# Gated heads of a two-layer fp32 step: matmuls in tiles of 64x128, 32x64 and 64x32, outputs by tokens, norms along rows

**Profile.** How to read it: one execution, slowest core, us unless ns; L and a number is a source line. 1 busy time by engine, 2 the same in 40 slices (tenths; PEclk the granted TensorE clock), 3 DMA queues, 4 the chain that set the end, 5 groups by cost and what they waited for, 6 DMA issues and landing times.

```text
span 1230.3 us, 23529 instructions
## 1 busy us (share of the span) xinstructions
PE 1190.3 (97%) x8108; PEld 1146.0 (93%) x8108; DVE 652.7 (53%) x1251; ACT 580.7 (47%) x964; POOL 764.5 (62%) x592
## 2 busy tenths in 40 slices
PE   5999999999999999999999999999999999999995
PEld 4897899999999999999989879999999999999995
DVE  5355367763776652255162643867468565405533
ACT  6574334443446664344355633443443566524532
POOL 3664546554777777777775554555557767777772
PEclk9999999999999999999999999999999999999998
DMA  7754534443544445444566554434444444444451
GB/s 267 255 186 156 172 123 156 140 123 103 189 138 150 142 152 154 146 146 153 159 210 203 189 194 148 153 109 123 140 129 146 148 143 151 146 148 153 149 152 57
DMA packets 53207, 190.72 MB, mean 155 GB/s; under 512 B 6032, under 2 KB 7312, under 8 KB 52880
## 3 DMA queue, kind: packets, MB, share of 16 engines
q1 hardware_dynamic: 43632, 159.15, 41.4%
q10 hardware_dynamic: 9504, 30.56, 6.6%
HBM read 181.15 MB, written 8.53 MB: 154 GB/s over the span
## 4 chain that ended last, share of the span: by engine, by line
PE 88%; DVE 6%; DMA 2%; issue 2%; ACT 1%; POOL 1%; SPq 0%; DVEq 0%; ACTq 0%; POOLq 0%
PE bank L1070 44%; PE bank L1101 28%; PE bank L1112 6%; DMA raw<-w 2%; PE bank L1306 1%; PE bank L1283 1%; PE bank L1327 1%; PE bank L1324 1%; DVE arena L679 1%; DVE arena L769 1%; POOL wlo L251 1%; DVE arena L946 1%; PE bank L1195 1%; PE bank L1184 1%; ACT whi L286 1%
## 5 line engine op out<-in xcount | busy, mean ns | idle before, releaser
L251 POOL TENSOR_TENSOR wlo<-raw,whi 128x512 fp32r<-128x512 f32 x588 | 764.3, 1321 | 446.9 <-PE bank L1101 233.9
L286 ACT ACTIVATE whi<-raw 128x1024 fp32r<-128x1024 f32 x294 | 310.7, 1057 | 287.6 <-PE bank L1070 167.1
L1101 PE MATMUL bank<-oh,whi 128*128 128x320 f32 x848 | 269.9, 318 | 3.8 <-DVE arena L964 2.1
L1101 PE MATMUL bank<-ol,whi 128*128 128x320 f32 x848 | 264.7, 312 | 0.0
L1101 PE MATMUL bank<-oh,wlo 128*128 128x320 f32 x848 | 264.6, 312 | 0.0
L1070 PE MATMUL bank<-hh,whi 128*128 128x320 f32 x832 | 257.8, 310 | 0.4 <-DVE hl L956 0.4
L1070 PE MATMUL bank<-hl,whi 128*128 128x320 f32 x832 | 257.1, 309 | 0.0
L1070 PE MATMUL bank<-hh,wlo 128*128 128x320 f32 x832 | 257.1, 309 | 0.0
L1101 PEld LDWEIGHTS bank<-oh,whi 128*128 128x128 f32 x848 | 161.8, 191 | 9.4 <-issue 3.7
L1101 PEld LDWEIGHTS bank<-ol,whi 128*128 128x128 f32 x848 | 161.7, 191 | 0.3
L1101 PEld LDWEIGHTS bank<-oh,wlo 128*128 128x128 f32 x848 | 161.5, 190 | 0.0
(11 more groups left out here) (195 smaller groups left out, 1536.2 us busy)
## 6 DMA issues: line engine op xcount, KB each, us to landing
raw<-w SPq DMA_DIRECT2D x296, 512.0 KB, 3.6
arena<-cache_k ACTq DMA_DIRECT2D x16, 512.0 KB, 5.9
arena<-cache_v ACTq DMA_DIRECT2D x16, 512.0 KB, 5.2
arena<-st_in ACTq DMA_DIRECT2D x8, 512.0 KB, 5.6
sst_out<-arena ACTq DMA_DIRECT2D x8, 512.0 KB, 3.2
con<-consts SPq DMA_DIRECT2D x1, 1288.0 KB, 13.6
x<-x_in SPq DMA_DIRECT2D x2, 640.0 KB, 10.6
arena<-mem_in SPq DMA_DIRECT2D x2, 512.0 KB, 6.5
```

What stands on the lines that cost most here:

```text
L251: i = pool.tensor_tensor(out=wlo[:, s % 2, h], in0=raw[:, s, h], in1=whi[:, s, h].bitcast(f32), op=ALU.subtract)
L286: nc.scalar.activation(whi[:, s, :], raw[:, s, :], ACT.Copy).then_inc(hi_ready, 1)
L1101: r = MM(o, a, b[:, k, 0:n], start=k == 0 and i == 0, stop=k == KT_ - 1 and i == 2, skip_group_check=True)
```

**Starting point.**

| what | before |
|---|---|
| measured, median of 3 | 1232.63 us |
| the profiled execution, its span | 1232.07 us, 1230.3 us |
| TensorE (PE) busy, granted clock | 97% of the span, 0.99 |
| GpSimd (POOL), VectorE (DVE), ScalarE (ACT) busy | 62%, 53%, 47% |
| TensorE idle ahead of the first group of units (L1130) | 9.9 us |
| one unit after another in the gated stage (start of sigmoid to start of sigmoid, no heads' work between) | 3.52 us |
| TensorE busy, scores L1295 (256 columns, x32) and L1297 (128, x16) | 8.2 us, 3.1 us |
| sample part of the outputs, L1321 (x32) | 4.5 us |
| mean L1352 (512 columns, x8), L1353 (128, x8) | 4.1 us, 1.5 us |
| sum of squares L1357 (512 columns, x16), L1358 (128, x16) | 8.3 us, 3.1 us |
| VectorE, prompt states L906: one 64x128 update | 348 ns, 14 in a row take 5.29 us |
| VectorE, 320 columns from PSUM (L964); ScalarE, 320 columns (L532), a table load | 484 ns; 0.44 us, 1.28 us |

**Computes.**

```python
def step(S, inp):
    qc, kc, vc, lc = inp
    b = jnp.cumsum(lc, axis=1)
    b_last = b[:, -1]
    q_dec = qc * jnp.exp(b)
    k_dec = kc * jnp.exp(-b)
    k_end = kc * jnp.exp(b_last[:, None] - b)
    scores = jnp.where(causal, jnp.einsum('bthk,bshk->bhts', q_dec, k_dec), 0.0)
    o = jnp.einsum('bthk,bhkv->bthv', q_dec, S) + jnp.einsum('bhts,bshv->bthv', scores, vc)
    S = jnp.exp(b_last)[..., None] * S + jnp.einsum('bshk,bshv->bhkv', k_end, vc)
    return S, o
...
o_gla = rms_norm(o_gla, g) * jax.nn.silu(gr)
o_ret = head_group_norm(o_ret, g) * jax.nn.silu(rg)   # also takes the mean away
merged = gate0 * (o_gla @ w_br_gla) + gate1 * (o_ret @ w_br_ret) + gate2 * (o_xa @ w_br_xa)
```

**Modification.** The heads' matmuls no longer multiply zeros. Scores take one head's 64 rows (64x128 tiles), the two heads in two banks. Chunk updates take the chunk's own 32 rows and the head's 64 columns (32x64 tiles), 16 for 8; sample updates likewise over two halves of four samples, and come after the outputs. Outputs are made with tokens on partitions: the part inside chunks as 128x128, the states' part in 64x32 tiles (14 for 7, and 16 for 8 for the samples). The norms go along the row: VectorE takes the mean away in pairs 2 and 3, ScalarE squares with a sum along the row and takes the root of six columns, VectorE inverts these and multiplies. After the seventh unit six 128x128 transposes turn the normed rows back. The masking of keys by chunk, the centring matmul, the matmul with ones and the reciprocals of 512 and 128 columns go; states are updated in 128 rows instead of twice 64.

```diff
...
-        qz = sb("qz", [P, 2, T])
+        qp = sb("qp", [P, 320])
...
+        o_s = ar(4864)
         S = at(o_s, NCH, P)
         s0 = at(o_s + 1024, 2, 8, P)
-        kTm = at(o_s + 3072, 2, 8 * DK)
-        kTc = at(o_s + 4736, 2, NCH * DK)
-        scm = at(o_s + 4096, 2 * T)
+        kTm = at(o_s + 3072, 4, P)
+        scm = at(o_s + 4096, 2, 3 * P)
...
+        on, gsq = at(o_gn, 2, 3 * P), at(o_ke, 2, 3 * P)
+        o_sum, o_ss = sml[:, 64:70].rearrange("p (e a) -> p e a", e=2), sml[:, 56:62]
...
@@ -540,33 +541,38 @@
                     u = U_SIL + 8 * p
                     gated(u)
                     gated(u + 1)
-                    act.wait_ge(s_ready, lv * 8 + 2 * p + 2)
+                    act.wait_ge(s_ready, lv * 4 + p + 1)
                     act.dma_start(pst_out[lv, p], S[:, NCH - 1, :]).then_inc(out_s["pst"], 16)
                     gated(u + 2)
                     gated(u + 3)
-                    act.wait_ge(o_done, lv * 4 + p + 1)
-                    for j in range(2):
+
+                    def o_rms(p):
+
                         if p < 2:
-                            nc.scalar.activation(gsq[:, PART[j]], C[j][:, 0:2 * (SEQ, NS)[j]], ACT.Square).then_inc(gsq_ready, 1)
+                            act.wait_ge(o_done, lv * 4 + p + 1)
                         else:
-                            nc.scalar.activation(osb[:, PART[j]], C[j][:, 0:2 * (SEQ, NS)[j]], ACT.Copy).then_inc(osb_ready, 1)
+                            act.wait_ge(oc_ready, lv * 4 + 2 * (p - 1))
+                        for e in range(2):
+                            for a in range(3):
+                                src = (C[e] if p < 2 else on[:, e])[:, a * P:(a + 1) * P]
+                                nc.scalar.activation(gsq[:, e, a * P:(a + 1) * P], src, ACT.Square,
+                                                     accum_out=o_ss[:, 3 * e + a:3 * e + a + 1]).then_inc(osq_ready, 1)
+                        act.wait_ge(osq_ready, lv * 24 + 6 * p + 6)
+                        nc.scalar.activation(o_ss, o_ss, ACT.Sqrt, scale=1.0 / DV, bias=zp[:, 0:1] if p < 2 else zp[:, 1:2]).then_inc(osr_ready, 1)
+
+                    if p < 2:
+                        o_rms(p)
                     gated(u + 4)
...
-                        act.wait_ge(xc_done, lv * 2 + p - 1)
-                        for j in range(2):
-                            nc.scalar.activation(gsq[:, PART[j]], C[j][:, 0:2 * (SEQ, NS)[j]], ACT.Square).then_inc(gsq_ready, 1)
+                        o_rms(p)
...
+                    act.wait_ge(snew, lv * 4 + p + 1)
                     act.dma_start(sst_out[lv, p], s0[:, p % 2]).then_inc(out_s[f"sst{p % 2}"], 16)
                     gated(u + 6)
+                    for e in range(2):
+                        act.wait_ge(of_ready, lv * 8 + 2 * p + e + 1)
+                        nc.scalar.activation(hh[:, 2 * p + e, :], C[e][:, 0:T], ACT.Copy).then_inc(ohr, 1)
...
                 def query_operands(p):
 
                     dve.wait_ge(qd_ready, lv * 4 + p + 1)
-                    for e in range(2):
...
+                    V.tensor_copy(qp[:, :].rearrange("p (a r c) -> p a r c", a=2, r=4)[:, :, :, 0:8],
+                                  qd[:, p, SEQ:T].rearrange("p (a r t) -> p a r t", a=2, r=4)).then_inc(qp_ready, 1)
+
+                def batch_keys(p):
 
                     dve.wait_ge(kt_ready, lv * 4 + p + 1)
-                    for e in range(2):
-                        for a in range(2):
-                            V.tensor_tensor(out=kTc[:, e, 4 * a * DK:4 * (a + 1) * DK].rearrange("p (c k) -> p c k", k=DK),
-                                            in0=masked(kT[:, p, a, e * DK:(e + 1) * DK], 4),
...
+                    V.tensor_tensor(out=kTm[64:128, :, :],
+                                    in0=kT[64:128, p, 2, :].rearrange("p (o k) -> p o k", o=1).to_broadcast([64, 4, P]),
+                                    in1=con[64:128, K_BM:K_BM + 4].rearrange("p (b o) -> p b o", o=1).to_broadcast([64, 4, P]),
+                                    op=ALU.mult).then_inc(ktm_ready, 1)
...
                     if p:
                         dve.wait_ge(out_s["pst"], lv * 64 + p * 16)
                     for c in range(NCH):
-                        for e in range(2):
...
-                                i = V.scalar_tensor_tensor(out=S[rows_, c, :], in0=S[rows_, c - 1, :], scalar=dec, in1=update_of(B, c, e),
...
+                        update = B[c % 4][:, c // 4 * P:(c // 4 + 1) * P]
+                        dec = sml[:, 40 + 8 * p + c:41 + 8 * p + c] if p < 2 else con[:, K_DE + 2 * (p - 2):K_DE + 2 * (p - 2) + 1]
+                        if c == 0:
+                            i = V.tensor_copy(S[:, 0, :], update)
+                        else:
+                            i = V.scalar_tensor_tensor(out=S[:, c, :], in0=S[:, c - 1, :], scalar=dec, in1=update, op0=ALU.mult, op1=ALU.add)
+                        if c < NCH - 1:
+                            link(i)
+                        else:
+                            i.then_inc(s_ready, 1)
...
                     for e in range(2):
-                        V.copy_predicated(scm[:, e * SEQ:(e + 1) * SEQ], mask[:, 0:SEQ], C[0][:, e * SEQ:(e + 1) * SEQ]).then_inc(scm_ready, 1)
-                        V.copy_predicated(scm[:, 2 * SEQ + e * NS:2 * SEQ + (e + 1) * NS], mask[:, SEQ:T],
-                                          C[1][:, e * NS:(e + 1) * NS]).then_inc(scm_ready, 1)
+                        V.copy_predicated(scm[:, e, 0:T], mask, C[e][:, 0:T]).then_inc(scm_ready, 1)
...
+                    dve.wait_ge(o_done, lv * 4 + p + 1)
+                    if p >= 2:
+                        for e in range(2):
+                            link(V.tensor_reduce(out=o_sum[:, e], in_=tiles_of(C[e][:, 0:3 * P]), axis=AX.X, op=ALU.add))
+                            V.scalar_tensor_tensor(out=tiles_of(on[:, e]), in0=per_tile(o_sum[:, e]), scalar=-1.0 / DV, in1=tiles_of(C[e][:, 0:3 * P]),
+                                                   op0=ALU.mult, op1=ALU.add).then_inc(oc_ready, 1)
                     if p < 3:
-                        chunk_keys(p + 1)
+                        query_operands(p + 1)
                     dve.wait_ge(us_done, lv * 4 + p + 1)
+                    for b in range(DEC_BATCH):
+                        dec = zdec[:, p, b:b + 1] if p < 2 else con[:, K_DE + 2 * (p - 2) + 1:K_DE + 2 * (p - 2) + 2]
+                        i = V.scalar_tensor_tensor(out=s0[:, p % 2, b, :], in0=s0[:, p % 2, b, :], scalar=dec,
+                                                   in1=B[2 + b // 4][:, b % 4 * P:(b % 4 + 1) * P], op0=ALU.mult, op1=ALU.add)
+                    i.then_inc(snew, 1)
+                    if p == 0:
...
+                    dve.wait_ge(osr_ready, lv * 4 + p + 1)
+                    link(V.reciprocal(o_ss, o_ss))
+                    for e in range(2):
+                        V.tensor_tensor(out=tiles_of(on[:, e]), in0=tiles_of((C[e] if p < 2 else on[:, e])[:, 0:3 * P]), in1=per_tile(o_ss[:, 3 * e:3 * e + 3]),
+                                        op=ALU.mult).then_inc(on_ready, 1)
...
                         batch_keys(p + 1)
...
-                    for j in range(2):
-                        dve.wait_ge(gsr_ready, lv * 8 + 2 * p + j + 1)
-                        link(V.reciprocal(gri[:, PART[j]], gri[:, PART[j]]))
...
-                                        op=ALU.mult).then_inc(of_ready, 1)
...
+                    for e in range(2):
+                        dve.wait_ge(ot_done, lv * 8 + 2 * p + e + 1)
+                        V.tensor_tensor(out=C[e][:, 0:T], in0=C[e][:, 0:T], in1=sil[:, 2 * p + e, :], op=ALU.mult).then_inc(of_ready, 1)
...
+                    for e in range(2):
+                        dve.wait_ge(ohr, lv * 8 + 2 * p + e + 1)
+                        V.tensor_tensor(out=hl[:, 2 * p + e, :], in0=C[e][:, 0:T], in1=hh[:, 2 * p + e, :].bitcast(f32),
                                         op=ALU.subtract).then_inc(olr, 1)
...
@@ -1276,94 +1254,91 @@
 
                 def chunk_updates(p):
 
-                    pe.wait_ge(ktc_ready, lv * 16 + 4 * p + 4)
-                    for i in range(NCH):
-                        j, e = i // 2, i % 2
-                        h = 2 * (p % 2) + e
-                        r = MM(B[j // 2][:, (j % 2 * 2 + e) * P:(j % 2 * 2 + e + 1) * P], kTc[:, e, j * P:(j + 1) * P],
-                               vt[:, p // 2, j // 2, h * P:(h + 1) * P], start=True, stop=True, skip_group_check=True)
+                    for c in range(NCH):
+                        r0 = c % 4 * CHUNK
+                        for e in range(2):
+                            h = 2 * (p % 2) + e
+                            r = MM(B[c % 4][64 * e:64 * e + 64, c // 4 * P:(c // 4 + 1) * P], kT[r0:r0 + CHUNK, p, c // 4, e * DK:(e + 1) * DK],
+                                   vt[r0:r0 + CHUNK, p // 2, c // 4, h * P:(h + 1) * P], start=True, stop=True, skip_group_check=True)
```

(128 more changed lines are left out.)

56 lines of the change are left out of this document (6 added, 50 removed).

**Outcome.** New time over old: 0.964, so faster.

The kernel after takes 1188.61 us (median of 4 runs, 1187.29 to 1189.01) against 1232.87 us before (4 runs, 1231.08 to 1234.46): a ratio of 0.964, 95% interval 0.9623 to 0.9656, or 44.3 us less. The profiled execution has a span of 1187.2 us against 1230.3.

A forecast was written before the change was run, and what follows sets the result against it. TensorE was taken to bound the kernel. The heads' matmuls were to fall from 101.6 to 56 us, 46 us less, with 5 us given back for switches and waits: 1192 us, range 1180 to 1211.

The forecast's parts named there:

- TensorE bounds the kernel: Heads' matmuls: TensorE, busy 97% of the span with no idle ahead of them, sets the time; work off VectorE gains nothing.
- An instruction of the four groups in 32x64 and 64x32 tiles at 31 ns, in rows as in columns: Updates, chunk outputs, sample outputs, sample updates: 31 ns an instruction, known for column groups, assumed for rows; 31 us in all.
- Scores, inside chunks, transposes: Heads' other matmuls after: 96 scores at 61 ns, 6 us; 96 inside chunks at 131, 12.6; 48 transposes at 137, 6.6.
- The sum of busy times before and after: Heads' matmul groups on TensorE: 101.6 us before, 56 us after, so 46 us less.
- 5 us given back for switches of tile shape and for waits on the normed rows: Between tile shapes, and at the turned rows of pairs 2 and 3: switches and short waits take back 5 us.

**Why the prediction was right.**

The forecast was 1192 us, 41 us less; measured were 1188.6 us, 44.3 less. The direction, the bound and the cause held. That the sum came within 4 us is partly luck: the gain on the heads' work was put 8 us too high, 5 us were taken off for another reason, and 4.8 us of clock were missing.

**Main cause.** TensorE sets the time, and small plain-fp32 matmuls on different positions of its array run side by side. In wall time the heads' own work on TensorE fell from 85.8 to 48.0 us, 37.7 of the 43.1 us by which the span fell: about 30 us in the scores, updates and outputs, and 7.6 us in the norms, where six transposes a pair took the place of the matmuls with ones and with the centring matrix. Changing nothing but the order, so that the calls of one tile position stood next to each other, gave back 23.4 us (1212.05 us), and the sample updates and outputs went from 34 and 38 to 80 and 76 ns an instruction, 20.5 and 19.5 us in all where the full-size ones before took 15.6 and 15.4. So the gain of these groups is overlap, not small size.

**TensorE bounds the kernel: right.** It stayed 97% busy. With VectorE's old work put back beside the new (645 us busy for 534, its results not read) the kernel took 1190.5 us, 1.9 more, in two waits of 1 us outside the heads' blocks.

**An instruction of the four groups in 32x64 and 64x32 tiles at 31 ns, in rows as in columns: right in the sum.** It was 21 ns for the chunk updates (32x64, eight positions), 23 for the chunks' states (64x32, eight positions), 34 and 38 for the sample updates and outputs (four positions): 29.2 us for the 31 forecast. That tiles in different rows overlap was assumed, with no row of the trace before to show it; when the calls of one head were all issued ahead of the other's (1200.3 us), sample updates differing only in rows cost 50 ns and sample outputs differing only in columns 53, so both directions overlap. The Trainium skill, page "TensorEngine Tiling (Array Packing)", section "Key Properties", says that different tiles can load weights and multiply in parallel; the trace agrees, with starts 7 ns apart.

**Scores, inside chunks, transposes: 6, 12.6 and 6.6 us forecast, 8.4, 12.0 and 6.6 measured.** The miss in the scores is mostly the tail of the two groups: by their starts they cover 0.815 us a pair, 6.5 us in all. Their first round of two takes 214 ns to the next, the others of 128 columns 111 or 112.

**The sum of busy times before and after (101.6 and 56 us, so 46 less): mis-sized by 8 us.** The 56 was met (56.2), but a group's busy time, before as after, holds the tail of its last instruction, up to 160 ns that the next group overlaps. With many short groups a pair that adds up: the wall times are 85.8 and 48.0 us, a gain of 37.7, not 46.

**5 us given back for switches of tile shape and for waits on the normed rows: the waits did not come.** No wait for normed rows is in the wait list of the kernel after. It was close: in one pair the second head's rows were ready at 286.10 us, and the transposes, 109 ns apart from 285.88 on, reach them at 286.20. Switches do cost: from the last start of one tile shape to the first of another 197 to 205 ns go by, where a round takes 112. But that is already in the blocks' wall times. This term stood in, by chance, for the tails.

**Missing: the clock.** The sum had it at nothing. In the profiled executions four stretches of 3.4 us at 1.2 GHz lay behind the outputs blocks of the kernel before, at 1.5 us each (8.51 us for 49 matmuls with a stretch, 6.97 without), and one is left after, 1.4 us: 4.8 us of gain. Their number varies between executions of one kernel, with mean granted clocks of 0.987 to 0.992 in 28 executions of the kernel before and 0.993 to 0.995 in 4 of the kernel after. The means also count the last stretch of each execution, at half clock with TensorE all but idle (9.5 us before, 12.9 us after, with 0.06 and 1.4 us of matmuls in them), so they give no price.

What in the outputs blocks brings the half clock is open. Cutting them in two, with the same instructions, did away with the stretches behind them, but the kernel was no faster (1233.2 us for 1231.6, timed together), since TensorE then waited 2.2 us for VectorE in the first pair of each layer. It is not the length of a block alone. The first block of each pair in the kernel before is as long (4.58 us for 4.61) and made of full-size fp32 matmuls too, and none of the eight had a stretch behind it. The kernel after with the calls of one tile position next to each other has second blocks of 6.53 us, and in its one execution no stretch in or behind any of the eight. So the shorter block of the kernel after (3.89 us) is not what spared it, as far as one execution shows. The outputs of before differ from both in having mostly 64 and 16 moving columns; no run changed that alone.

**What to carry to other kernels.**

Where operands are padded with zeros to fill TensorE's array, cut the matmul to its real rows and columns and let neighbours in the program take different positions: with 128 moving fp32 columns a round of two, four or eight positions took about 112 ns, the time of one full instruction. Order the calls so that neighbours in the program lie on different positions, and spread them over as many as there are. With four instructions of one position in a row and eight positions nothing to speak of was lost (5.9 for 5.5 us); with eight in a row and four positions the time doubled (20.5 for 8.8 us). Count such work by the starts of the instructions around it, not by adding the busy times of short groups. Look at the granted clock of each stretch as well, and not only at its mean: here 4.8 of 43.1 us were the clock's.

**What the hardware showed that was not expected.**

Differences between successive starts of one chunk-updates group (32 instructions) and one sample-updates group, ns, worked out from the trace of the kernel after:

```
chunk updates, 8 positions:   7 7 6 7 7 6 7 113 | 7 7 6 7 7 6 7 62 | 7 8 5 7 7 6 7 63 | 6 8 6 6 7 7 6
sample updates, 4 positions:  7 6 7 140 | 7 6 7 89 | 7 6 7 89 | 7 7 6 89 | 7 7 6 90 | 6 7 7 89 | 6 7 7 89 | 7 6 7
```

Full-size fp32 instructions start 112 ns apart (the part inside chunks: 111 to 112). Behind the first round, which takes 50 ns more, a round of eight takes 7 x 7 + 63 = 112 ns, one of four 3 x 7 + 90 = 111 ns: the time of one full instruction.

By the trace, TensorE starts matmuls of different positions out of the program's order, though the description of the kernel before says otherwise: two of the sample outputs started at 169.69 us, ahead of six chunk outputs (169.76 on) that precede them. The Trainium skill, page "TensorE: Matmul & The Clock Gate", section "The mechanism", says that matmuls start and end strictly in order; for starts this trace shows otherwise, and the measurement decides. For ends no run here shows it, as ends are modelled.

The half clock came while TensorE had no idle time at all: busy 4.90 of 4.90 us before it fell, at the end of a block of full-size fp32 outputs. With only the chunk updates in small tiles and the sample updates behind the outputs, 6.39 us of full-size fp32 in one piece, it came 4.2 us after the block's start and stayed for 6.8 us, once; three more blocks had 3.4 us of it. It also came behind waits: at 600.8 us in the kernel after, TensorE had been busy for 1.92 of the 3.85 us before. Blocks of 4.58 us of full-size matmuls with 128 and 256 moving columns had none behind them.
